# Gathering copies of the attention stage on GpSimd, in another order of the steps

### Which function is being tuned?

```python
DILATED_PATTERNS = ((128, 1), (512, 4), (2048, 16))
...
    proj = h @ w_in[layer]
    a_u, a_v, a_gate, q, k, v, b_gate, gate_logits = jnp.split(proj, splits, axis=-1)
    y_a = chunked_spatial_gating(jax.nn.gelu(a_u), jax.nn.gelu(a_v),
                                 w_s[layer], b_s[layer], g_v[layer]) * jax.nn.silu(a_gate)
    y_b = dilated_attention(q, k, v) * jax.nn.silu(b_gate)
    g_a, g_b = jnp.split(jax.nn.sigmoid(gate_logits), N_BRANCHES, axis=-1)
    merged = g_a * (y_a @ w_proj_a[layer]) + g_b * (y_b @ w_proj_b[layer])
    x = x + merged @ w_out[layer]
```

### What does the change do?

The class copies leave ScalarE and VectorE, except for `KHC`. GpSimd now makes `QSC` and `VTC` by copies, and `KLC` by one subtraction (`K2` less `KHC`, both in class order) in place of a copy of `KL`. GpSimd does the first two in even stages, after its split of weights, and `VTC` in the stage `m == 1`, after `gate_y`. The product that makes the gated `MXL` moves on GpSimd from stage `m == 3` to the end of `m == 1`, and its store from the stage that follows `m == 2` to the one that follows `m == 1`. The transposes of `VT` no longer wait for `VTC`; the transposes of `VTC` do. The lists of steps of TensorE, ScalarE and VectorE are put in another order.

```diff
 PE_STEPS = [
-    "//s0///s1///t0 t1//s2 o0 o1 t2/t3/s3///o2 o3 v0 v1",
-    "s4/s5/t0 s6/s7 s0//s1 t1/s2/s3/o0/t2 o1//t3////o2 o3 c0 c1",
+    "//s0//s1///s2///t0/s3 t1//o0 t2 t3 o1//o2 o3 v0 v1",
+    "s4/s5/t0 s6/s7 s0/s1/s2/s3 t1///o0 t2//o1/t3/o2/o3/c0 c1",
 ]
 ACT_STEPS = [
-    "c1 O x V Q e0 K p0 p1 e1 j6 j7 w p2 p3 a d e2 e3",
-    "a v0 v1 w O e4 p0 e5 e6 e7 e0 e1 p1 e2 e3 p2 k p3 q y c0 d",
+    "O c1 a d x K e0 w j6 p0 p1 j7 e1 e2 p2 p3 e3",
+    "w v0 v1 a O e4 e5 p0 e6 e7 e0 e1 p1 e2 e3 p2 q p3 y k c0 d",
 ]
 DVE_STEPS = [
-    "u0 c1 r0 u1 j0 j1 j2 j3 j4 j5 r1 O l0 l1 r2 n0 K l2 l3 r3 m n1 n2 n3",
-    "v0 v1 r4 r5 r6 r7 l0 r0 r1 O r2 r3 l1 m l2 k l3 b q c0",
+    "O c1 r0 u0 r1 u1 j0 j1 j2 r2 j3 j4 j5 l0 n0 l1 m r3 l2 l3 n1 n2 n3",
+    "v0 v1 r4 r5 r6 r7 r0 r1 l0 r2 r3 O l1 b l2 m l3 q k c0",
 ]
...
                 load(Unit(U_ATT + 5, j, 4))
+                load_mixed(j)
                 load_qk(j + 1, 0, False)
                 swap_stats(Pair(0, j), 1)
-                load_mixed(j)
...
+            sp.wait_ge(sp_ya, 16 * KT)
             sp.wait_ge(q_lo, 2 * HEADS)
...
-                sp.wait_ge(sp_ya, 16 * k + 16)
                 sp.dma_start(XR[:, k % 6], d_ya[k]).then_inc(a_in[k % 6], 16)
...
+            def classes(pair, h):
+
+                pool.wait_ge(q_lo, pair.count(4, 2 * h + 1))
+                pool.wait_ge(k_hi, pair.count(4, 2 * h + 2))
+                pool.wait_ge(k_lo, pair.count(4, 2 * h + 1))
+                pool.tensor_tensor(class_rows(KLC[:]), by_class(K2[:]), class_rows(KHC[:]).bitcast(f32), ALU.subtract
+                                   ).then_inc(k_lo, 1)
+                pool.tensor_copy(class_rows(QSC[:]), by_class(QS[:, HALF:S]).bitcast(f32)).then_inc(q_lo, 1)
+
             def stage(pair, m, before=None, done=None, head=True):
                 if before:
                     split(pair.unit(m).plus(1))
-                if m == 1 and done:
-                    gate_y(done[0])
-                if m == 3:
+                if m % 2 == 0:
+                    classes(pair, m // 2)
+                if m == 1:
+                    pool.wait_ge(vt_step, pair.count(5, 2))
+                    pool.wait_ge(sp_t[0], pair.count(16, 16 * 12))
+                    if done:
+                        gate_y(done[0])
+                    pool.tensor_copy(class_rows(VTC[:]), by_class(VT[:])).then_inc(vt_step, 1)
                     pool.wait_ge(evac, pair.unit(0).count(1))
                     pool.wait_ge(mx_in, pair.count(16, 16))
                     pool.tensor_tensor(MXL[:], MXL[:], AG[:], ALU.mult).then_inc(ya_up, 1)
...
-                act.copy(class_rows(KHC[:]), by_class(KH[:].bitcast(f32))).then_inc(k_hi, 1)
-
-            def class_queries(pair, h):
-
-                act.wait_ge(q_lo, pair.count(4, 2 * h + 1))
-                act.copy(class_rows(QSC[:]), by_class(QS[:, HALF:S].bitcast(f32))).then_inc(q_lo, 1)
-
-            def class_values(pair):
-
-                act.wait_ge(v_in, pair.count(16, 16))
-                act.wait_ge(sp_t[0], pair.count(16, 16 * 12))
-                act.copy(class_rows(VTC[:]), by_class(VT[:])).then_inc(vt_step, 1)
+                act.copy(KHC[:].rearrange("p (r a) -> p r a", r=4), by_class(KH[:]).bitcast(f32)).then_inc(k_hi, 1)
...
-            def class_keys(pair, h):
-
-                dve.wait_ge(k_lo, pair.count(4, 2 * h + 1))
-                if h or pair.reg is not None or pair.off:
-                    dve.wait_ge(s_ready, pair.count(24, 12 * h))
-                dve.tensor_copy(class_rows(KLC[:]), by_class(KL[:].bitcast(f32))).then_inc(k_lo, 1)
```

More of the change, by code:

```diff
@@ L1211, in v_transposes @@
                     pe.wait_ge(v_in, pair.count(16, 16))
-                    pe.wait_ge(vt_step, pair.count(5, 1))
                 for b in range(4):
@@ L1220, in v_class_transposes @@
                 if q == 0:
+                    pe.wait_ge(vt_step, pair.count(5, 3))
                     pe.wait_ge(ttr, pair.count(24, steps_before(1) + 8))
@@ L1898, in store @@
             def store(pair, m):
-                if m >= 2:
+                if m == 1:
+                    act.wait_ge(ya_up, pair.count(1, 1))
+                    act.dma_start(d_ya[pair.index()], MXL[:]).then_inc(sp_ya, 16)
+                elif m >= 2:
                     act.wait_ge(evac, pair.unit(m).count(1))
                     act.dma_start((d_ga, d_gb)[m - 2][pair.index()], GAB[:, m - 2]).then_inc(sp_t[m - 2], 16)
-                if m == 2:
-                    act.wait_ge(ya_up, pair.count(1, 1))
-                    act.dma_start(d_ya[pair.index()], MXL[:]).then_inc(sp_ya, 16)
             def gated_hi(k):
@@ L1938, in stage @@
                         class_keys(pair, m // 2)
[L1939 to L1942, removed]
                     elif kind == "j":
@@ L1957, in stage @@
                             act.wait_ge(pv, pair.count(16, 0))
-                        act.wait_ge(vt_step, pair.count(5, n + (2 if kind == "v" else 4)))
+                        act.wait_ge(vt_step, pair.count(5, n + (1 if kind == "v" else 4)))
                         act.copy((VHL if kind == "v" else VCL)[:, :, 4 * n:4 * n + 4, 0:DH].rearrange("p h b d -> p b h d"),
@@ L2690, in stage @@
                         head_k(*after(pair, m))
-                    elif kind == "K":
-                        class_keys(pair, m // 2)
                     elif kind == "m":
```

### What does the profiler show before the change?

The page is one execution under the profiler, slowest core; times in us unless marked ns, Lnnn a source line. Parts: engine busy times, 40 slices in busy tenths (PEclk is TensorE's granted clock), DMA queues, the critical chain, the costliest instruction groups (busy, mean ns, idle before and its releaser), DMA issues.

```text
span 2315.8 us, 30904 instructions
## 1 busy us (share of the span) xinstructions
PE 2300.1 (99%) x11190; PEld 1924.7 (83%) x11190; DVE 1242.4 (54%) x1831; ACT 932.2 (40%) x1476; POOL 820.7 (35%) x549
## 2 busy tenths in 40 slices
PE   9999999999999999999999999999999999999999
PEld 7888888888888878888888888888888888878887
DVE  6444773864444442236855434566666666642435
ACT  5422222343333331224344223477677766731112
POOL 4322222355555543332465455512122222223322
PEclk9999999999999999999999999999999999999999
DMA  4111222232222242222322232433343334353233
GB/s 168 64 46 37 92 91 91 88 139 82 84 87 87 89 159 96 91 82 103 133 78 73 96 116 91 164 104 110 107 121 109 118 94 125 99 193 127 99 110 119
DMA packets 93971, 240.99 MB, mean 104 GB/s; under 512 B 30929, under 2 KB 35505, under 8 KB 93745
## 3 DMA queue, kind: packets, MB, share of 16 engines
q1 hardware_dynamic: 77504, 183.50, 24.7%
q10 hardware_dynamic: 16368, 56.15, 6.0%
HBM read 179.18 MB, written 60.42 MB: 103 GB/s over the span
## 4 chain that ended last, share of the span: by engine, by line
PE 95%; DVE 2%; DMA 1%; ACT 1%; issue 1%; SPq 0%; ACTq 0%; DVEq 0%
PE dense L913 18%; PE dense L914 18%; PE dense L915 18%; PE dense L1105 10%; PE dense L1107 10%; PE dense L1106 10%; PE aux L1297 1%; PE aux L1253 1%; PE aux L1252 1%; PE aux L1304 1%; PE aux L1280 1%; PE aux L1277 1%; PE aux L1194 1%; PE aux L1059 1%; PE aux L1273 1%
## 5 line engine op out<-in xcount | busy, mean ns | idle before, releaser
L785 POOL TENSOR_TENSOR w_lo<-w_raw,w_hi 128x512 fp32r<-128x512 f32 x246 | 380.5, 1568 | 1065.5 <-ACT w_hi L1414 1056.4
L913 PE MATMUL dense<-x_hi,w_hi 128*128 128x512 f32 x1424 | 568.5, 399 | 1.9 <-DVE x_lo L2064 1.9
L915 PE MATMUL dense<-x_hi,w_lo 128*128 128x512 f32 x1424 | 556.5, 391 | 0.0
L914 PE MATMUL dense<-x_lo,w_hi 128*128 128x512 f32 x1424 | 556.3, 391 | 0.0
L1414 ACT CAST w_hi<-w_raw 128x1024 fp32r<-128x1024 f32 x121 | 127.0, 1050 | 542.0 <-PE dense L915 528.4
L915 PEld LDWEIGHTS dense<-x_hi,w_lo 128*128 128x128 f32 x1424 | 267.7, 188 | 57.8
L841 POOL TENSOR_TENSOR w_lo<-w_sums,w_hi 128x512 fp32r<-128x512 f32 x144 | 230.1, 1607 | 229.2 <-ACT w_hi L1580 229.1
L913 PEld LDWEIGHTS dense<-x_hi,w_hi 128*128 128x128 f32 x1424 | 268.3, 188 | 51.1 <-DVE x_lo L2064 2.3
L914 PEld LDWEIGHTS dense<-x_lo,w_hi 128*128 128x128 f32 x1424 | 268.6, 189 | 45.5
L1105 PE MATMUL dense<-x_hi,w_hi 128*128 128x512 f32 x576 | 225.8, 392 | 1.1 <-DVE work L2396 0.9
L1107 PE MATMUL dense<-x_hi,w_lo 128*128 128x512 f32 x576 | 224.3, 389 | 0.0
(11 more groups left out here) (330 smaller groups left out, 3824.3 us busy)
## 6 DMA issues: line engine op xcount, KB each, us to landing
w_raw<-weights SPq DMA_DIRECT2D x163, 512.0 KB, 3.6
w_raw_b<-weights SPq DMA_DIRECT2D x34, 512.0 KB, 4.3
kept_qkv<-work ACTq DMA_DIRECT2D x24, 512.0 KB, 3.0
kept_m<-work ACTq DMA_DIRECT2D x22, 512.0 KB, 2.6
work<-kept_m SPq DMA_DIRECT2D x22, 512.0 KB, 3.4
residual<-xT SPq DMA_DIRECT2D x16, 512.0 KB, 7.0
kept_x<-residual ACTq DMA_DIRECT2D x16, 512.0 KB, 2.6
att_q<-kept_qkv SPq DMA_DIRECT2D x32, 256.0 KB, 5.2
```

The lines of the kernel that those rows point to most:

```text
L785: last = pool.tensor_tensor(WL[:, u.slot, at4], WR[:, u.slot, at4], WH[:, u.slot, at4].bitcast(f32), ALU.subtract)
L913: pe.matmul(dst, WH[:, u.slot, k], hi, start=(k == 0), stop=False)
L914: pe.matmul(dst, WH[:, u.slot, k], lo, start=False, stop=False)
L915: last = pe.matmul(dst, WL[:, u.slot, k], hi, start=False, stop=(k == nk - 1))
```

### How fast was the old version?

| | us |
|---|---|
| median of 3 runs | 2317.39 |
| lowest and highest | 2315.86, 2318.01 |
| the profiled execution's own time | 2318.01 |
| its span in the trace | 2315.8 |
| TensorE matmul busy | 2300.1 (99%) |
| VectorE busy | 1242.4 (54%) |
| ScalarE busy | 932.2 (40%) |
| GpSimd busy | 820.7 (35%) |

### Did it help?

New time over old: 1.0106, so slower.

The changed kernel takes 2341.1 us (median; 2339.67 to 2344.15) against 2317.07 us before: 24 us or 1.06% more, ratio 1.0106 with a 95% interval of 1.0088 to 1.0124. It lies outside the range and on the slower side.

A forecast was written before the change was run, and what follows sets the result against it. The prediction took TensorE to bound the kernel where the change acts. From 2317.07 us before, 0 us in seven pairs, 1 us saved at the attention's end and half a us given back led to 2316.8 us, range 2312.0 to 2323.0.

The forecast's parts named there:

- TensorE is full, and what ScalarE and VectorE give up is idle time: In one pair TensorE is busy 65.00 of 65.00 us; copies taken from ScalarE and VectorE free only idle time: 0 us gain.
- GpSimd has room for the added work: In a pair of the attention GpSimd has 15.79 of 65.00 us of work, so it can take the added work.
- 0 us for seven of the eight pairs: In seven of the eight pairs of the attention the change was expected to gain 0 us.
- Half a microsecond given back in scattered waits: Half a us was expected to be lost in scattered waits, as `t2` and `t3` now stand closer to `o2`.
- The strongest way to the slower side: GpSimd's `VTC` copy after `gate_y`: if it took double, TensorE would wait 1.3 us in each of eight pairs, about 2328 us.
- 1 us saved at the end of the attention: At the attention's end the last scores come earlier, so the exchange of the softmax's sums starts about 1 us earlier.

### Why was the prediction wrong?

**The main cause.** GpSimd's new subtraction for the class-ordered low part of the keys (2.94 us) starts right behind its weight split (the subtraction that makes the low part of the next gate's weights), just as VectorE scales the softmax blocks of the stage before. VectorE's scalings from SBUF to SBUF, 0.35 us each, didn't run while these instructions of GpSimd did: in a stage `m == 0` three took 5.30 us, and each ended 0.15 us after a GpSimd instruction; in a stage `m == 2` an early scaling of 0.29 us took 2.16 us. Behind them on VectorE stands a low part of the turned probabilities, for which TensorE then waits. This cost 2.13 of the 3.47 us by which each pair of heads became longer (66.46 to 69.93 us). With one added wait, which starts the gathers after the scalings and leaves everything else as it is, the kernel fell from 2341.1 to 2324.56 us; with the gathers cut to 4 elements a row it took 2324.26 us.

**The rest, 1.34 us a pair, comes with the new order of steps.** With the added wait and the old lists in the odd stages 0.81 us of it came back (2318.5 us, level with before at a ratio of 1.0006, 0.9996 to 1.0016). By the timeline about 1.05 us of the 1.34 are the same hold-up with other instructions of GpSimd. In the stage `m == 1` the new list puts the next head's bias, which reads two tables in SBUF, beside GpSimd's gating of `Y` (2.40 us) and ahead of two low parts: it took 3.20 us instead of 1.28, and the group behind it became 0.54 us longer. Then VectorE makes the low part of the next head's keys from two inputs in SBUF, beside the product for the gated `MXL`, which the change moved into this stage: it took 3.30 us instead of 1.23, and the group with the next head's first scores became 0.51 us longer. These two are read from the timeline; no run took these two GpSimd instructions away. Why the group with the next scores took 0.34 us more stays open.

**TensorE is full, and what ScalarE and VectorE give up is idle time: right as a reading, and not enough.** No time was won by taking work from ScalarE and VectorE. But full only said that nothing was to be gained. It said nothing on how much delay TensorE's waits would bear.

**"GpSimd has room for the added work": this is the step that failed.** From it the prediction took 0 us for seven of the eight pairs, where each distance from pair to pair became 3.47 us longer. It counted GpSimd's busy time (15.79 of 65 us; with the change 27.48 of 70) and not whom GpSimd stops while it works. The room was there: with the old order the same gathers on GpSimd cost nothing (2314.45 us, ratio 0.999, 0.998 to 1.0). It was the order that brought them together with the scalings. The trace before had no such meeting in its even stages, as the split came after the late scalings, and so the row of the scalings (350 ns) showed no sign of it.

The Trainium skill states the rule ("SBUF — State Buffer", section "Who interferes with whom"): VectorE and GpSimd share one pair of SBUF ports, a VectorE instruction contends for it if it runs in a two-port mode or has two SBUF inputs while GpSimd reads SBUF, and "Whoever issues first gets the shared pair for the whole instruction; the other **fully blocks**". The trace agrees: the scalings, the two-table bias and the low part of the keys waited for whole GpSimd instructions, and the low parts with one input in PSUM took 0.68 us beside GpSimd's cast. It agrees in the other direction too: the `VTC` copy took 2.06 us where VectorE was out of its way and 3.05 us in the loop, where it started during the bias. No row names the mode of a scaling. Undisturbed, they take 353 ns for 256 columns and 488 for 512, where the low parts take 425 and 689: about half the time for each further column. The rule gives the price of a meeting; which instructions meet is read from the timeline.

**Half a microsecond given back in scattered waits, as `t2` and `t3` stand closer to `o2`: wrong in place and size.** No wait of `o2` is in the trace, and the group in which the even stages now have `t2` and `t3` together with `o0` and `o1` took 3.28 us in each kernel whose low parts were in time. What the order cost by itself stood at `t3` in the stage `m == 1` and at the first two scores of the next head. It was 1.34 us a pair, 7 x 1.34 = 9.4 us over the seven distances, not 0.5 us in all.

**The strongest way to the slower side is a late `VTC`, at 2328 us: right on the side, wrong on the cause.** The `VTC` copy took 3.05 us instead of the 2.5 worked out, and still was there 1.2 us before its transposes. No wait of TensorE for GpSimd's results stands in the loop.

**1 us saved at the end of the attention, as the exchange of the softmax's sums starts earlier: not shown.** TensorE's idle time there stayed (3.6 us of 36 before, 3.45 after), and its waits for the scalings behind the exchange rose from 1.7 to 2.7 us. What differs is the granted clock, at 1.2 GHz for 3.4 us instead of 10.2: from 0.85 over 20 us and 0.87 over 16 us it came to 0.95 over 36 us, worth about 3.3 us (5.1 less 1.8). But it was 3.4 us with the old order of steps too, and the profiled execution of the kernel before, with a mean clock of 0.997, was the slowest of its four. In 31 further executions of that kernel the mean clock went from 0.997 to 0.999 and the time from 2320.98 to 2314.57 us. So how much of the 3.3 us is the change's is open, and that the stretch came out shorter is no merit of the prediction.

The terms add up for the two profiled executions. By the last pair's transposes of `VT` the changed kernel is 23.9 us behind (2001.64 against 1977.77 us). If the last pair's stages 1 to 3 lose what the others do (0.61 + 1.60 + 0.08 = 2.3 us), that makes 26.2 us, less 3.3 is 22.9, near the 23.5 us between the spans (2339.3 and 2315.8 us).

**Theories that fell on the way.** That the order alone is to blame fell with the added wait. That GpSimd's gathers are to blame wherever they stand fell with the old order. Two attempts to undo the meeting moved it: with the gathers back on ScalarE and VectorE, 1.11 us more on VectorE pushed other scalings into GpSimd's weight split (2341.64 us), and with the split made later it met the scalings at the end of the stage (2352.94 us).

### What carries over to other kernels?

Before work moves to GpSimd, list what VectorE does at that moment. In these traces scalings from SBUF to SBUF (three in 5.30 us) and instructions with two SBUF inputs (3.20 us instead of 1.28) waited for whole GpSimd instructions, and those with a PSUM input (0.68 us) didn't. Then look at what stands behind the held one in VectorE's order, as only that decides the cost: the same gathers were free in one order and cost 16.5 us in another. An idle share doesn't show this; an instruction whose mean rises with its shape unchanged (350 to 854 ns) does. One wait on the later engine gave back 16.5 of the 24 us.

### What did the runs show of the hardware that was not expected?

- A short VectorE instruction pays for the long GpSimd one: a scaling of 0.35 us took up to 2.99 us beside GpSimd's subtraction of 2.95 us.
- Each held scaling ended 0.15 us after the GpSimd instruction before it, and GpSimd's next instruction, started in between, held the next scaling: three in a row met three GpSimd instructions and never overtook one.
- GpSimd's copies that read with a step of 16 bytes took 1144 ns for 512 columns, and 2.06 us for 1024 where nothing held them. On ScalarE the strided copy of 1024 columns took 2.04 us against 1.05 us for a plain one.
- After a like amount of idle time (3.6 us, and 3.45 us in the changed kernel), the clock stayed at 1.2 GHz for 10.2 us in the one trace of the kernel before and for 3.4 us at the end of the attention in all seven others, the one with the old order of steps among them. Why stays open.
